# Layer 0's modulation pieces, first expert halves and decayed keys moved

**Profiler page.** One profiled execution on the slowest core, in us unless ns is written; L12 is line 12 of the kernel. 1 busy time (PEld: TensorE's weight loads), 2 busy tenths in 40 slices (PEclk: granted clock), 3 DMA queues, 4 the chain that ended last, 5 costly groups with the idle time before them and its releaser, 6 DMA issues. The chain is left out here.

```text
span 3056.8 us, 47849 instructions
## 1 busy us (share of the span) xinstructions
PE 2830.2 (93%) x16950; PEld 2259.5 (74%) x16950; DVE 2123.8 (69%) x2557; ACT 1569.5 (51%) x2232; POOL 734.9 (24%) x1256
## 2 busy tenths in 40 slices
PE   7999997689599999999987989999998949999998
PEld 4767886678277777777767878888887738888887
DVE  4577945745677677776755457777765589999997
ACT  3212214533155555555544456676674237777775
POOL 1000003800011121221205765665620001111111
PEclk9999998889699999999998999999999979999999
DMA  6366315444787787887862000000012489999995
GB/s 243 131 213 209 124 55 220 138 145 159 319 346 289 293 296 291 293 304 293 307 213 81 18 10 25 17 18 19 8 67 104 145 322 386 396 389 398 396 395 188
DMA packets 129983, 631.45 MB, mean 207 GB/s; under 512 B 15057, under 2 KB 29521, under 8 KB 71090
## 3 DMA queue, kind: packets, MB, share of 16 engines
q1 hardware_dynamic: 117554, 591.87, 50.5%
q0 software_dynamic: 12288, 37.75, 4.9%
HBM read 563.41 MB, written 66.16 MB: 206 GB/s over the span
## 5 line engine op out<-in xcount | busy, mean ns | idle before, releaser
L2172 DVE TENSOR_TENSOR ex_wlo<-ring,ex_whi 128x2048 fp32r<-128x2048 f32 x384 | 877.7, 2290 | 228.5 <-ACT ex_whi L2101 223.2
L2101 ACT CAST ex_whi<-ring 128x2048 fp32r<-128x2048 f32 x384 | 727.6, 1904 | 260.7 <-PE psum L2066 207.8
L2066 PE MATMUL psum<-ex_whi,ex_xh 128*128 128x512 f32 x1024 | 403.8, 394 | 4.5 <-DVE ex_xl L2186 4.5
L2066 PE MATMUL psum<-ex_whi,ex_xl 128*128 128x512 f32 x1024 | 399.4, 390 | 0.0
L2066 PE MATMUL psum<-ex_wlo,ex_xh 128*128 128x512 f32 x1024 | 398.7, 389 | 0.0
L2066 PEld LDWEIGHTS psum<-ex_whi,ex_xh 128*128 128x128 f32 x1024 | 192.3, 188 | 49.9 <-issue 11.5
L481 PE MATMUL psum<-fr_whi,fr_hh 128*128 128x512 f32 x560 | 222.0, 398 | 5.4 <-DVE fr_hl L666 2.5
L2066 PEld LDWEIGHTS psum<-ex_whi,ex_xl 128*128 128x128 f32 x1024 | 192.2, 188 | 40.8
L2066 PEld LDWEIGHTS psum<-ex_wlo,ex_xh 128*128 128x128 f32 x1024 | 192.4, 188 | 38.5
L481 PE MATMUL psum<-fr_wlo,fr_hh 128*128 128x512 f32 x560 | 217.4, 390 | 0.7 <-DVE fr_wlo L672 0.7
L481 PE MATMUL psum<-fr_whi,fr_hl 128*128 128x512 f32 x560 | 217.4, 390 | 0.0
(11 more groups left out here) (327 smaller groups left out, 6031.6 us busy)
## 6 DMA issues: line engine op xcount, KB each, us to landing
ring<-in_moe_w SPq DMA_DIRECT2D x384, 1024.0 KB, 8.6
fr_raw<-in_mod_w SPq DMA_DIRECT2D x24, 1024.0 KB, 5.1
rec_d<-fr_work SPq DMA_DIRECT2D x72, 256.0 KB, 2.6
rest_w<-in_mod_w SPq DMA_DIRECT2D x16, 1024.0 KB, 20.2
fr_raw<-in_ev_w_in SPq DMA_DIRECT2D x14, 1024.0 KB, 6.0
ring<-rec_d SPq DMA_DIRECT2D x10, 1024.0 KB, 15.9
h_d<-ring SPq DMA_DIRECT2D x18, 512.0 KB, 3.0
fr_arena<-in_mod_w SPq DMA_DIRECT2D x8, 1024.0 KB, 12.0
```

The costliest lines, as they stand in the source:

```text
L2066: last = nc.tensor.matmul(g.psum[:, 2 + i % 2, :], x[:, 4 * b + k, :], w[n][:, k, :], start=(b == 0 and k == 0 and first == 0), stop=(b == ...
L2101: nc.scalar.copy(whi[m % RING][:, :, :], slot(i)[:, 4 * b:4 * b + 4, :]).then_inc(hi_set, 1)
L2172: nc.vector.tensor_tensor(wlo[n][:, :, :], slot(i)[:, 4 * b:4 * b + 4, :], whi[n][:, :, :].bitcast(F32), ALU.subtract).then_inc(lo_set, 1)
```

**Timings so far.**

| what | value |
|---|---|
| time, median of three runs | 3061.05 us (3060.86 to 3065.16) |
| the profiled execution's own time; its span | 3058.62 us; 3056.8 us |
| busy share: TensorE, its weight loads, VectorE, ScalarE, GpSimd | 93%, 74%, 69%, 51%, 24% |
| retention steps around 540 us: 540 to 580 us | TensorE 33.05, VectorE 38.27, ScalarE 22.64, GpSimd 32.17 us busy of 40; clock 1.00 |
| layer 0, tiles of the output products: 700 to 740 us | TensorE 40.00, VectorE 19.89, ScalarE 13.19 us busy of 40; DMA share 0.45 |
| last affinities of layer 0 turned | 776.64 us |
| layer 0, sort: 780 to 800 us | TensorE 11.07, VectorE 19.11, ScalarE 0.00 us busy of 20; clock 0.63; DMA share 1.01, 411 GB/s |
| `Rest` products (L1794): first, last piece | 784.3 us; 822.43 us and 1.94 us long |
| 820 to 840 us | TensorE 7.42, VectorE 2.54, ScalarE 5.05 us busy of 20; clock 0.57; DMA share 0.80 |
| layer 1: last sort result (`idx_x`), first expert product | 2484.83 us; 2496.49 us |

**Computes.**

```python
def even_mixer(hx, hc, w_in, ...):                       # layer 0: retention | convolution
    def branch(h, rope):
        q, k, v, gf, gb, bv, bg = jnp.split(h @ w_in, EVEN_SPLIT, axis=-1)
        ...
    qc, kc, vc, gfc, gbc, bvc, bgc = branch(hc, False)
    oc_f, st_f = retention_chunkwise(qc, kc, vc, lg_f, zero)
    ...
    return merge(ox_f, flip_seq(ox_b), ...)              # gated sum | conv, @ w_out

def retention_chunkwise(q, k, v, log_gamma, state0):     # chunks of 128 tokens, 4 heads of 128
    ...
    def step(state, qkv):
        qc, kc, vc = qkv
        s = jnp.einsum('bhid,bhjd->bhij', qc, kc) * intra
        o = jnp.einsum('bhij,bhjv->bhiv', s, vc) + jnp.einsum('bhid,bhdv->bhiv', qc, state) * xi
        state = state * decay_chunk + jnp.einsum('bhjd,bhjv->bhdv', kc * zeta, vc)
        return state, o

def ec_moe(h, router_w, w_gate, w_up, w_down):           # 16 experts; 128 of 1024 (32 of 256) tokens each
    aff = jax.nn.softmax(jnp.einsum('bnd,de->bne', h, router_w), axis=-1)
    gates, idx = lax.top_k(aff.transpose(0, 2, 1), cap)
    xs = jax.vmap(lambda hb, ib: hb[ib])(h, idx)
    a = jnp.einsum('becd,edf->becf', xs, w_gate)
    u = jnp.einsum('becd,edf->becf', xs, w_up)
    y = jnp.einsum('becf,efd->becd', jax.nn.silu(a) * u, w_down) * gates[..., None]
    ...                                                  # scatter-add over the tokens

def reference(x, c, ctx, c_ctx, mod_w, mod_b, ...):      # D = 1024, 1024 latent + 256 context tokens
    for l in range(2):
        mod_x = silu(c) @ mod_w[l] + mod_b[l]            # six rows: shift, scale, gate, twice
        mod_c = silu(c_ctx) @ mod_w[l] + mod_b[l]
        ...
        x = x + g1 * ox                                  # ox: even_mixer (l=0), latent attention (l=1)
        hx = ada_modulate(x, norm2_g[l], sh2, sc2)
        x = x + g2 * ec_moe(hx, router_w[l], w_gate[l], w_up[l], w_down[l])
        ...                                              # the same for ctx in layer 0
    return x
```

**Modification.** In retention the decayed keys `kc * zeta` are made by ScalarE, one head per instruction, and no longer by GpSimd. In `mixer_out` of layer 0, four of the 16 modulation pieces are loaded into the ring during tiles 2 to 5, six right after the last tile's sum is stored, and six after that; all products on them precede the turns of the sorted ranks, the row stores go out before halves 2 and 3 of the first expert, and the split output weights and the experts' split halves now share one allocation, `g.parts`. In both layers the high parts of the first expert's first four halves, and the low part of its first, are made at the end of `mixer_out` and no longer at the start of `experts`. The idle turns at the start of layer 0's `experts` go from 20 to 4.

```diff
             def _(pool):
-                def decayed_keys(i, d):
-                    pool.wait_ge(rec_in[order[d][i]], 16)
-                    if i:
-                        pool.wait_ge(kv_sum[d], i)
-                    nc.gpsimd.tensor_tensor(heads_view(kz[d][:, :]),
-                                            heads_view(rec[order[d][i]][:, R_K * HALF:(R_K + 1) * HALF]),
-                                            per_head(zeta[:, d * HEADS:(d + 1) * HEADS], HD), ALU.mult).then_inc(kz_set[d], 1)
-
                 def gated_output(i, d):
...
                     nc.gpsimd.tensor_tensor(crs[:, :], cve[:, :], g.mhalf[:, 0:1], ALU.pow).then_inc(c_root, 1)
-                    if i + 2 < NT:
-                        for d in dirs:
-                            decayed_keys(i + 1, d)
                     if i:
...
 
+                def decayed_keys(i, d):
+                    act.wait_ge(rec_in[order[d][i]], 16)
+                    if i:
+                        act.wait_ge(kv_sum[d], i)
+                    for h in range(HEADS):
+                        n = d * HEADS + h
+                        last = nc.scalar.activation(hs(kz[d], h), hs(rec[order[d][i]], h, R_K * HALF), ACT.Copy,
+                                                    scale=zeta[:, n:n + 1])
+                    last.then_inc(kz_set[d], 1)
+
+                act.wait_ge(tables_made, 1)
+                for d in dirs:
+                    decayed_keys(0, d)
                 cut(0)
                 for i in range(NT):
                     if i:
                         normalise(i - 1, 1)
+                    if i + 2 < NT:
+                        for d in dirs:
+                            decayed_keys(i + 1, d)
                     act.wait_ge(c_shift, i + 1)
...
         ret = [carve(HALF) for b in range(2)]
-        w_at = nc.sbuf_base
-        w_high, w_low = tile("w_high", [P, WOUT], F32R), tile("w_low", [P, WOUT], F32R)
+        w_high, w_low = g.parts[:, 0:WOUT], g.parts[:, WOUT:2 * WOUT]
+        mix_at = nc.sbuf_base
         mix_high, mix_low = ([tile(f"{n}{b}", [P, D], F32R) for b in range(2)] for n in ("mix_high", "mix_low"))
-        assert nc.sbuf_base == w_at + 16 * BANK * Rest.SLOTS
+        assert nc.sbuf_base == mix_at + 16 * BANK * 2
         ssq, ms, nmax, esum, rsm, ssq_end = (tile(n, [P, 1]) for n in ("ssq", "ms", "nmax", "esum", "rsm", "ssq_end"))
...
         aff_turned, affT_set = sem("aff_turned"), sem("affT_set")
-        wh, wl = (w[:, :].rearrange("p (k n) -> p k n", k=KD) for w in (w_high, w_low))
+        wh, wl = (w.rearrange("p (k n) -> p k n", k=KD) for w in (w_high, w_low))
         gn = tile("gn", [P, HEADS])
         gn_in = sem("gn_in")
         w_pieces = [slice(n * WOUT // 4, (n + 1) * WOUT // 4) for n in range(4)]
 
         affT_clear = sem("affT_clear")
         ro = Routing(nc, io, g, layer, tile, sem)
-        rest = Rest(nc, io, g, w_at, sem) if even else None
+        first_hi_set, first_lo_set = sem("first_hi_set"), sem("first_lo_set")
+        rest = Rest(nc, io, g, mix_at, sem) if even else None
         END = nt - 1
+
+        def half_of(m):
+
+            i, b = ORDER[m]
+            return g.ring[:, i * PIECE:(i + 1) * PIECE].rearrange("p (k n) -> p k n", k=KD)[:, 4 * b:4 * b + 4, :]
 
...
 
-                def step(a):
+                def step(a, early=None):
                     if a.plus(2).exists(nt):
                         load_mix(a.plus(2))
+                    if early is not None:
+                        if early == 0:
+                            sp.wait_ge(wh_set, 4)
+                            sp.wait_ge(wl_set, 4)
+                        rest.load(sp, early)
                     sp.wait_ge(x_set, a.t + 1 + int(ends(a)))
                     settle(sp, g)
                     sp.dma_start(rows(res, place(a)), x[a.b]).then_inc(x_out[a.b], 16)
+                    if even and ends(a):
+                        sp.wait_ge(summed, nt + 2)
+                        for j in range(rest.EARLY, rest.EARLY + 6):
+                            rest.load(sp, j)
                     sp.wait_ge(h_set, a.t + 1)
...
                     rest.vectors(sp)
-                run(sp, step, nt // 2, streams - 1, XT // 2 - 1)
                 if even:
-                    sp.wait_ge(summed, nt + 2)
-                    for j in range(rest.SLOTS):
+                    for t in range(nt):
+                        step(At(t // 2, t % 2), t - 2 if 0 <= t - 2 < rest.EARLY else None)
+                    for j in range(rest.EARLY + 6, rest.PIECES):
                         rest.load(sp, j)
+                else:
+                    run(sp, step, nt // 2, streams - 1, XT // 2 - 1)
                 for b in range(2):
                     sp.wait_ge(x_out[b], 16 * (nt // 2 + 1))
                     settle(sp, g)
                     sp.wait_ge(h_out[b], 16 * (nt // 2 + 1))
                     settle(sp, g)
-                sp.wait_ge(affT_set, nt)
                 if even:
-                    for j in range(rest.SLOTS, rest.PIECES):
-                        rest.load(sp, j)
-                    sp.wait_ge(rest.read, rest.PIECES - 2)
-                    ro.weights(sp, range(RING))
-                    rest.store(sp)
+                    sp.wait_ge(rest.read, rest.EARLY)
+                    ro.weights(sp, range(2))
+                    for n in range(rest.CHUNKS):
+                        rest.store(sp, n)
+                    ro.weights(sp, range(2, RING))
+                    sp.wait_ge(rest.stored, 32 * rest.CHUNKS)
                 else:
+                    sp.wait_ge(affT_set, nt)
                     ro.weights(sp, range(HALVES))
...
                     pe.wait_ge(y_set, END + 1)
-                    rest.products(pe, range(12))
+                    rest.products(pe, range(rest.PIECES))
                 ro.turn(pe)
-                if even:
-                    rest.products(pe, range(12, rest.PIECES))
 
...
                 ro.sort(dve)
+                dve.wait_ge(first_hi_set, 1)
+                nc.vector.tensor_tensor(g.parts_of(1, 0), half_of(0), g.parts_of(0, 0).bitcast(F32),
+                                        ALU.subtract).then_inc(first_lo_set, 1)
+                dve.wait_ge(first_lo_set, 1)
 
...
                 if even:
-                    rest.add(pool, 0)
+                    for n in range(rest.CHUNKS):
+                        rest.add(pool, n)
                 ro.tokens(pool)
-                if even:
-                    rest.add(pool, 1)
 
...
                     rest.take(act)
+                else:
+                    act.wait_ge(summed, nt + 2)
+                for m in range(RING):
+                    act.wait_ge(g.half_in[m], 16 + 16 * NE * layer)
+                    nc.scalar.copy(g.parts_of(0, m), half_of(m)).then_inc(first_hi_set, 1)
+                act.wait_ge(first_hi_set, RING)
         sem.release()
...
 
+    EARLY = 4
     SLOTS = 10
...
         self.bias, self.row = ([carve(BANK) for n in range(self.CHUNKS)] for m in range(2))
-        self.w = [nc.alloc_sbuf_tensor_at(f"rest_w{j}", [P, 4 * BANK], F32, offset=at + 16 * BANK * j)
-                  for j in range(self.SLOTS)]
-        self.w_in = [sem(f"rest_w_in{j}") for j in range(self.SLOTS)]
+        later = [8, 9] + list(range(8)) + [8, 9]
+        slots = [nc.alloc_sbuf_tensor_at(f"rest_w{j}", [P, 4 * BANK], F32,
+                                         offset=g.parts_at + 8192 * j if j < 8 else at + 8192 * (j - 8))[:, :]
+                 for j in range(self.SLOTS)]
+        self.w = [g.ring[:, j * 4 * BANK:(j + 1) * 4 * BANK] for j in range(self.EARLY)] + [slots[j] for j in later]
+        self.w_in = [sem(f"rest_w_in{j}") for j in range(self.PIECES - 2)]
         self.c_in, self.bias_in, self.zeroed, self.c_set = (
...
     def load(self, sp, j):
-        if j >= self.SLOTS:
-            sp.wait_ge(self.read, j - self.SLOTS + 1)
-        sp.dma_start(self.w[j % self.SLOTS][:, :], rows(self.io["mod_w"], KD * self.FIRST + j)
-                     ).then_inc(self.w_in[j % self.SLOTS], 16)
-
-    def store(self, sp):
-        for n in range(self.CHUNKS):
-            sp.wait_ge(self.summed, n + 1)
-            a = (self.FIRST + n) * 4 * BANK
-            for s in range(2):
-                dst = self.io["mod_d"][s, a:a + 4 * BANK].rearrange("(q n) -> q n", q=4)
-                sp.dma_start(dst, self.row[n][s:P:32, :]).then_inc(self.stored, 16)
-        sp.wait_ge(self.stored, 32 * self.CHUNKS)
+        last = self.PIECES - 2
+        if j >= last:
+            sp.wait_ge(self.read, self.EARLY + j - last + 1)
+        sp.dma_start(self.w[j], rows(self.io["mod_w"], KD * self.FIRST + j)).then_inc(self.arrival(j)[0], 16)
+
+    def arrival(self, j):
+
+        last = self.PIECES - 2
+        return (self.w_in[j], 16) if j < last else (self.w_in[self.EARLY + j - last], 32)
+
+    def store(self, sp, n):
+        sp.wait_ge(self.summed, n + 1)
+        a = (self.FIRST + n) * 4 * BANK
```

(31 more changed lines are left out.)

**After the run.** The kernel now needs 0.53% less time.

The changed kernel takes 3048.63 us (median of five runs, 3042.41 to 3051.0) against 3063.26 us before, timed beside it (five runs, 3060.86 to 3073.51): a ratio of 0.9947, 95% interval 0.9933 to 0.9962, so 0.53% faster (the quotient of the two medians alone is 0.9952). The profiled execution took 3043.5 us with a span of 3041.7 us; before it was 3058.62 and 3056.8.

A forecast was written before the change was run, and what follows sets the result against it. It took the program at the change to be bound by stage ends, not TensorE. Gains of 14.5 (layer 0), 2 (layer 1) and 5.5 us (retention) made 22, less 2, giving 3041 us, range 3034 to 3051.

The forecast's parts named there:

- The layer 0 term: Layer 0's tail and experts' start: first expert product at about 829.5 us instead of 844.19, 14.5 us gained.
- its own additions for landing, turns and splitting: Layer 0, after the next stage's start at about 821: 4 us for gathers landing, 2 for turns, 2 for splitting tokens.
- The layer 1 term: Start of layer 1's experts: 7.30 us of high parts leave, 20 idle turns stay, low part closes; 2 us gained.
- The retention term: Retention: GpSimd's 2.04 us gone from beside a 0.99 us VectorE operation shortens eight steps by 0.7 us each; 5.5 us gained.
- The route to a slower kernel: Retention: ScalarE's 2.93 us fall onto each step's chain, 23.4 us against 16.5 gained, giving 3068 us; slower had 0.03.
- the 2 it took off for the clock and for ScalarE's gap: Whole kernel: 2 us deducted from the 22 us sum for the clock at the experts' start and ScalarE's tight gap.

**Why the prediction was right in direction and in its largest term, and where its terms were not.**

The change made the kernel 0.53% faster (3048.63 us against 3063.26 us). The forecast was 3041 us, 3034 to 3051, from 3061 us before. The time is inside the range, but the gain is 15 to 16 us and not 20, and two of the three terms were sized wrong.

**Main cause: four of layer 0's 16 modulation pieces no longer queue for the DMA in the stage's tail.** With all 16 pieces loaded after the last tile again, the first expert product followed the last affinities by 63.13 us in place of 53.37, and the ratio to the kernel before was 0.9984 in place of 0.9947. These 9.8 us are most of the 13.9 us that layer 0's tail gained (67.23 to 53.37). The tiles hid the four loads: from 700 to 740 us TensorE stayed busy for 40.00 of 40 us while the DMA share rose from 0.45 to 0.61. The rest is mostly a shorter start of the experts' stage, 5.2 us in place of 8.7 from its first instruction to the first product. In the profile of the changed kernel the gain stayed whole through the experts, which took 751.58 us from their first product to their last scatter, against 751.55 before. In two kernels with the same code there, which differed in retention alone, they took 752.45 and 753.11 us.

**The layer 0 term, 14.5 us, was right in size (13.9 us), and that is in part luck, since its parts missed in opposite directions.** The prediction put the first product at 829.5 us, 8.5 after a stage end at 821, while its own additions for landing, turns and splitting make 8, so 829. It let the last modulation products end at 805 us, 28.0 us after the last affinities; they ended after 34.1 us (47.4 before). It let the sort, its low part and the gathers close the stage, with the four high parts done by 818 us. They ended at 820.95 and closed it themselves, because two of the halves were sent only at 811.46 us, behind the row stores. So the stage closed about 4 us later after the last affinities than forecast (48.1 us; the forecast's 821 less 776.96 is 44.0), and the start behind it was 5.2 us and not 8.5, since the tokens had landed when four idle turns were over. Sending all four halves ahead of the stores brought the product 1.0 us forward, but the experts then took 1.05 us longer.

The prediction also counted the 7.31 us of high parts at the start as one of the costs that the change removes. With all splits put back at the start, high parts ahead of the tokens and all, the stage closed 3.7 us sooner (44.4 us after the last affinities) and its start took 8.7 us, and the product came after 53.03 us instead of 53.37: in layer 0 moving them gained nothing. Seen this way the moved loads and stores alone made the whole gain, 14.2 us. The fewer idle turns matter only with the high parts moved: with these at the start it took 8.7 us from the stage's start to the first product, with 20 turns as with 4; with them moved it took 8.3 us with 20 turns and 5.2 with 4.

**The layer 1 term, 2 us, failed.** The first product came 0.6 us earlier after the last sort result, and the first expert then took 0.74 us longer; with the splits put back both differences were gone. The forecast had the low part of 2.3 us close the stage, but left out what it does to the gather beside it, which took 2.25 us in place of 1.10 with the splits back. It also left out what follows the first product: only one low part was made ahead, so VectorE made four in a row behind that product (8.89 us) where it had made two (4.48 us), its product of the activations came late, and TensorE waited 0.48 us for it, which it does not do with the splits back. The rest of the 0.74 us was not traced.

**The retention term, 5.5 us, was mis-sized: it was about 2 us** (93.29 us from first to last normalisation, against 95.48 before and 95.25 with the keys back on GpSimd). The failed step is that without GpSimd's 2.04 us of keys the one-column VectorE operation would be short in each of eight steps. It got longer, 0.99 to 1.22 us, because GpSimd went straight on to its next product, which now ran beside it; a middle step took 10.36 us and not 10.13. With that product moved out of the way the operation took 0.16 us and the step 9.65, so the wait was real and the cure was not; and even then the step was 0.5 us shorter than before, not 0.7. What did gain is that in two steps GpSimd's keys, gating and addition had together delayed the reciprocal roots for which ScalarE's next normalisation waits: 11.44 and 11.98 us became 10.36 and 10.65. With the keys back on GpSimd these steps took 11.44 and 11.96 again. The first step became 0.87 us shorter, but 0.6 us of that is only its first normalisation coming later, held up by ScalarE's first keys.

That the VectorE operation waits agrees with what the Trainium skill states in "SBUF — State Buffer", section "Who interferes with whom": a VectorE instruction with two SBUF inputs and a GpSimd instruction that reads SBUF can't run together, and the later one is blocked until the first ends. Here the VectorE operation ended 0.02 to 0.03 us after GpSimd's product, both before and after.

**The route to a slower kernel**, ScalarE's keys on the chain of each step for 23.4 us, did not happen. They took 2.44 us a step, and ScalarE still waited 1.23 us for VectorE behind them.

The prediction's arithmetic on the whole, 22 us less 2, was 4 to 5 us too much: 3.5 in retention, 2 in layer 1 and 0.6 in layer 0, less the 2 it took off for the clock and for ScalarE's gap; the whole profiled execution is 15.1 us shorter. The intervals between marks give 2.2 (retention), 13.9 and -0.1 us; the rest lies in spans between them whose code did not change, where executions differ by about 1 us.

**What to carry to other kernels.**

When a stage ends behind a row of large loads, count the loads and move those whose data do not depend on the stage under work that leaves the DMA idle: four loads moved gave back 9.8 us, 2.4 us for each. A stall beside another engine's instruction is not removed by taking that instruction away; look at what that engine runs next, for it moves up into the same place. Work moved from the start of a stage to the end of the one ahead gains only if the ahead stage would have waited anyway, and it brings its own waits for data along. Follow a gain of 1 us past the point where it is made: here a first product 1 us sooner began at a lower clock and gave it back.

**What the runs showed of the hardware.**

- GpSimd's issue of an indirect gather was stretched by a VectorE subtraction of two SBUF tiles running beside it: 2.72 us in place of 1.21 us in layer 0, 2.25 us in place of 1.10 us in layer 1, and 2.74 us in place of 0.95 us for expert 1's gather where the splits stood at the start of the stage. Each of the three ended 0.8 to 1.1 us after the subtraction did. The Trainium skill reports in "SBUF — State Buffer", section "Who interferes with whom", that an operation of this kind (`tensor_tensor`) had not been seen to stall DMA from GpSimd; for these gathers the measurement says otherwise.
- TensorE's clock at the start of layer 0's experts: in the run with 20 idle turns the granted clock was 0.50 (1.2 GHz) both from 821 to 830 us, where TensorE did nothing, and from 831 to 835 us, under the turns, which took 4.50 us. In the changed kernel it was 0.50 from 813 to 822 us, 0.61 from 822 to 827 and 1.00 (2.4 GHz) from 827 to 831 us, and its products began at the full clock. That wasn't the four turns' doing alone, for in the run with all halves ahead of the stores, with four turns too, it was still 0.50 from 823 to 828 and 0.67 from 828 to 832 us: the first two products took 1.20 us there, against 0.70 us. The eight profiles fall into two groups. In four of them, the kernel before and the changed one among them, the clock was 1.00 in the 4 us from the first product, and the experts took 751.55 to 751.60 us to their last scatter. In the other four it was 0.59 to 0.76 there, and they took 752.45 to 753.11 us. What decides between them was not found: two of the slower four have the changed kernel's code there.
- Of two products, one of VectorE and one of GpSimd, that began 0.05 us apart in the first step of retention, the later was drawn out: VectorE's 1.77 us in place of 0.68 before, and GpSimd's 1.77 us in place of 1.27 after.
- ScalarE scaled 128 columns out of SBUF in 0.31 us each (2.44 us for eight) and normalised as many out of PSUM in 0.37 us each (2.93 us for eight).
